# The opening of a two-layer encoder: the first four units multiply rows that are only scaled, and root and shift are put to their results

## The diff under test

All four first units now multiply rows that are only scaled. The lots are laid out anew: lots 0 to 3 hold the scales of two rows each, lots 4 to 7 the shifts of two rows each. The tokens are loaded two rows at a time between the lots, and the weights of units 0 and 1 stand before lot 1; `cond` comes after lot 7. The sum of squares moves between the rows of units 0 and 1, and the root is spread before unit 2. The products of the shift with the raw weights of four units (`shift_sums`) stand within unit 2. DVE multiplies the four results by the root, shift is added in the silu and in the product, and the finished rows are made while unit 3 releases the scaled ones, for unit 4 on. Units 4 to 7 are peeled out of the loops in part. The 32 waking matmuls become 16, 14 and 7 in three places, and GpSimd begins its table loads after the raw weights of unit 5 have arrived, no longer after those of unit 3.

```diff
--- before.py
+++ after.py
...
-LAG = 3
-WAKE = 32
+WAKE = (16, 14, 7)
...
-            for j in range(KD // 2):
+            def tokens(j):
                 e.dma_start(x[:, 2 * j:2 * j + 2, :], a["x"][:, 2 * j:2 * j + 2, :]).then_inc(x_in[j].sem, 16)
-            e.dma_start(ident_q[:, :], a["ident_q"]).then_inc(consts_in.sem, 16)
-            for t, src in ((eps, "eps"), (ident, "ident"), (ada_b, "ada_b"), (final_g, "final_g")):
-                e.dma_start(t[:, :], a[src]).then_inc(consts_in.sem, 16)
-            e.dma_start(norm_g[:, :, :], a["norm_g"]).then_inc(consts_in.sem, 16)
...
-                            for j in range(4):
-                                if j < 2:
-                                    ada_lot(j)
-                                elif j == 2:
-                                    for lot in range(2, ADA_LOTS):
-                                        if lot == 4:
-                                            e.dma_start(cond[:, :], a["c"].broadcast_to([P, KD * P]))\
-                                                .then_inc(cond_in.sem, 16)
-                                        ada_lot(lot)
+                            tokens(0)
+                            ada_lot(0)
+                            for t, src in ((ident_q, "ident_q"), (eps, "eps"), (ada_b, "ada_b")):
+                                e.dma_start(t[:, :], a[src]).then_inc(consts_in.sem, 16)
+                            e.dma_start(norm_g[:, :, :], a["norm_g"]).then_inc(consts_in.sem, 16)
+                            for j in range(2):
                                 load(0, 0, j, a[name + "_in"][j], KD)
+                            tokens(1)
+                            ada_lot(1)
+                            for t, src in ((ident, "ident"), (final_g, "final_g")):
+                                e.dma_start(t[:, :], a[src]).then_inc(late_in.sem, 16)
+                            for j in range(2, 4):
+                                tokens(j)
+                                ada_lot(j)
+                            for j in range(2, 4):
+                                load(0, 0, j, a[name + "_in"][j], KD)
+                            for lot in range(4, ADA_LOTS):
+                                ada_lot(lot)
+                            e.dma_start(cond[:, :], a["c"].broadcast_to([P, KD * P])).then_inc(cond_in.sem, 16)
...
-            e.wait_ge(arrived[3].sem, 16)
+            e.wait_ge(arrived[1].sem, 16 * 2)
...
-            def first_pair(l, n, banks, s):
...
+            def shift_sums(units):
+                for j in range(0, units, 2):
+                    for k in range(KD):
+                        for h in range(4):
+                            c0 = k * P + HALF * h
+                            mm = e.matmul(PS[32 * h:32 * h + 32, 7, j * HALF:(j + 2) * HALF]
+                                          .rearrange("p (a n) -> p a n", a=2),
+                                          mod[:, k:k + 1].broadcast_to([P, 32]), raw[:, j:j + 2, c0:c0 + HALF],
+                                          start=(k == 0), stop=(k == KD - 1), skip_group_check=True)
+                mm.then_inc(shift_mm.sem, 1)
+            def wake(count):
+                for _ in range(count):
+                    e.matmul(PS[:, 3, 0:P], ones_mean[:, :], ones_mean[:, :], start=True, stop=True)
+            def opening_units(banks):
+                def row_there(k):
+                    e.wait_ge(yh_done.sem, k + 1)
+                    e.wait_ge(yl_done.sem, k + 1)
+                def rows(j, ks):
+                    unit(0, j, j, KD, banks[j], uh, ul, row_there if j < 2 else None, ks, j == 3)
+                first_sums(0)
+                wake(WAKE[1])
+                rows(0, range(0, 2))
+                rows(1, range(0, 2))
+                first_sums(1)
+                wake(WAKE[2])
+                rows(0, range(2, 4))
+                first_sums(2)
+                rows(1, range(2, 4))
+                first_sums(3)
+                rows(0, range(4, 6))
+                e.wait_ge(ssq_done.sem, ssq_done.at(0, 6))
+                token_sums(ssq[:, :], True, False)
+                e.wait_ge(sq_done.sem, sq_done.at(0, 8))
+                mm = token_sums(sq[:, 1, :], False, True)
+                mm.then_inc(norm_mm.sem, 1)
+                rows(1, range(4, 6))
+                rows(0, range(6, 8))
+                rows(1, range(6, 8))
+                e.wait_ge(consts_in.sem, 16 * 4)
+                e.wait_ge(late_in.sem, 16 * 2)
+                e.wait_ge(rstd_done.sem, rstd_done.at(0, 1))
+                spread()
+                first_sums(4)
+                rows(2, range(0, 3))
+                first_sums(5)
+                first_sums(6)
+                first_sums(7)
+                rows(2, range(3, 5))
+                e.wait_ge(first_mods.sem, ADA_LOTS // 2)
+                shift_sums(4)
+                rows(2, range(5, 8))
+                rows(3, range(0, 8))
...
-                            first_pair(l, l * UNITS + n0, (0, 2), s)
-                            in_unit(0, 2)
+                            opening_units((0, 2, 1, 3))
...
-                        in_unit(0, 3)
-                    with e.Fori(1 - half, F // 2) as i:
+                            in_unit(0, 3)
...
-            for _ in range(WAKE):
-                e.matmul(PS[:, 3, 0:P], ones_mean[:, :], ones_mean[:, :], start=True, stop=True)
-            e.wait_ge(consts_in.sem, 16 * 6)
-            norm(0, 0)
+            wake(WAKE[0])
+            e.wait_ge(cond_done.sem, 1)
...
+            def scaled_row(k):
+                e.wait_ge(first_scale.sem, k // 2 + 1)
+                e.activation(uh[:, k, :], x[:, k, :], ACT.Identity, scale=scale_eff[:, k:k + 1], bias=eps[:, 2:3])\
+                    .then_inc(yh_done.sem, 1)
+            def shifted_row(k):
+                if k < KD - 1:
+                    e.wait_ge(row_used.sem, k + 1)
+                else:
+                    multiplied(0, 3)
+                e.wait_ge(t_done.sem, k + 1)
+                e.wait_ge(first_mods.sem, k // 2 + 1)
+                e.activation(uh[:, k, :], xn[k][:, :], ACT.Identity, bias=mod[:, k:k + 1]).then_inc(uh_done.sem, 1)
+            def first_silu(p):
+                e.wait_ge(first_out.sem, 2 * p + 1)
+                e.wait_ge(shift_done.sem, 4)
+                e.activation(silu_s[:, p, :], silu_s[:, p, :], ACT.Silu, bias=shift_out[:, 2 * p:2 * p + 1])\
+                    .then_inc(silu_done.sem, 1)
+            def first_hh(p):
+                e.wait_ge(h_done.sem, h_done.at(0, p + 1))
+                e.activation(hh[:, p, :], h32[:, p, :], ACT.Copy).then_inc(hh_done.sem, 1)
+            squares(range(0, 2))
+            split(0, 0, 0, 0, KD)
+            e.wait_ge(consts_in.sem, 16 * 4)
+            scaled_row(0)
+            scaled_row(1)
+            split(0, 0, 0, 1, KD)
+            squares(range(2, 4))
+            scaled_row(2)
+            scaled_row(3)
+            squares(range(4, 8))
+            for k in range(4, KD):
+                scaled_row(k)
             e.activation(warm[:, 0:1], eps[:, 0:1], ACT.Sqrt)
             root(0, 0)
-            def first_row(k):
-                e.wait_ge(first_mods.sem, 2 * k + 2)
-                e.wait_ge(xn_done.sem, k + 1)
-                if k >= 4:
-                    e.wait_ge(ul_done.sem, k - 3)
-                e.activation(uh[:, k, :], xn[k][:, :], ACT.Identity, scale=scale_eff[:, k:k + 1], bias=mod[:, k:k + 1])\
-                    .then_inc(uh_done.sem, 1)
-                e.activation(first_t[k % 4], xn[k][:, :], ACT.Identity, scale=scale_eff[:, k:k + 1],
-                             bias=mod[:, k:k + 1]).then_inc(t_done.sem, 1)
-            split(0, 0, 0, 0, KD)
-            first_row(0)
-            first_row(1)
-            split(0, 0, 0, 1, KD)
-            for k in range(2, KD):
-                first_row(k)
-                if k == 5:
-                    e.wait_ge(cond_in.sem, 16)
-                    e.activation(cond[:, :], cond[:, :], ACT.Silu).then_inc(cond_done.sem, 1)
+            split(0, 0, 0, 2, KD)
+            e.wait_ge(rstd_mm.sem, 1)
+            e.activation(gate_hold[:, :], PS[:, 6, :], ACT.Copy).then_inc(first_root.sem, 1)
+            split(0, 0, 0, 3, KD)
             e.sem_inc(mods_done.sem, 1)
+            e.wait_ge(cond_in.sem, 16)
+            e.activation(cond[:, :], cond[:, :], ACT.Silu).then_inc(cond_done.sem, 1)
+            shifted_row(0)
+            first_silu(0)
+            for k in range(1, 5):
+                shifted_row(k)
+            split(0, 1, 0, 0, KD)
+            shifted_row(5)
+            first_hh(0)
+            shifted_row(6)
+            shifted_row(7)
+            first_silu(1)
+            split(0, 1, 0, 1, KD)
+            first_hh(1)
...
+            add_square(0, -1, 1)
+            e.wait_ge(consts_in.sem, 16 * 4)
...
+                scales = k < ADA_LOTS // 2
+                d = 2 * (k % (ADA_LOTS // 2))
```

(161 more changed lines are left out.)

29 lines of the change are left out of this document (11 added, 18 removed).

## The program it belongs to

```
cond = silu(c)
for l in range(2):
    sh1, sc1, g1, sh2, ... = split(cond @ ada_w[l] + ada_b[l], 9)
    h = (x * rsqrt(mean(x*x) + 1e-6) * ffn1_norm_g[l]) * (1 + sc1) + sh1
    gate, up = split(h @ ffn1_w_in[l], 2)        # 1024 x 5632
    x = x + 0.5 * g1 * ((silu(gate) * up) @ ffn1_w_out[l])
    ... token mixing with sh2, sc2, g2; a second feed-forward with sh3, sc3, g3
final rmsnorm
```

## Where the time went without the edit

| what | value |
| --- | --- |
| median of the runs | 2326.06 us |
| the profiled execution, its own time | 2327.99 us |
| its span in the trace | 2326.3 us |
| PE busy | 2302.5 us (99%) |
| PEld, DVE, ACT, POOL busy | 80%, 55%, 37%, 5% |
| granted TensorE clock, mean | 0.995 |
| chain that ended last | PE 93%, DVE 3%, ACT 1%, issue 1%, DMA 1% |

### Profiler output for the unedited kernel

One profiled execution on the slowest core, in us unless ns is written; L12 is line 12 of the kernel. 1 busy time (PEld: TensorE's weight loads), 2 busy tenths in 40 slices (PEclk: granted clock), 3 DMA queues, 4 the chain that ended last, 5 costly groups with the idle time before them and its releaser, 6 DMA issues.

```text
span 2326.3 us, 37275 instructions
## 1 busy us (share of the span) xinstructions
PE 2302.5 (99%) x14356; PEld 1872.5 (80%) x14356; DVE 1284.4 (55%) x1860; ACT 852.4 (37%) x1277; POOL 113.7 (5%) x220
## 2 busy tenths in 40 slices
PE   8999999999999999999999999999999999999998
PEld 6888888777778888888878888887777788888887
DVE  4554556786457664433475545577756576443334
ACT  5231224542455543223342212345225555331222
POOL 1000000020000000000000000101000000000000
PEclk8999999999999999999999999999999999999999
DMA  8564563353334344433245645623332353453231
GB/s 317 193 211 154 178 204 125 100 145 96 99 114 151 112 136 153 145 99 104 95 135 189 209 138 196 212 96 106 116 102 91 118 178 95 148 170 101 90 113 60
DMA packets 96182, 325.38 MB, mean 140 GB/s; under 512 B 12904, under 2 KB 15624, under 8 KB 95040
## 3 DMA queue, kind: packets, MB, share of 16 engines
q1 hardware_dynamic: 57936, 215.56, 28.5%
q0 software_dynamic: 23760, 82.48, 11.3%
q10 hardware_dynamic: 14368, 25.70, 3.1%
HBM read 306.34 MB, written 14.73 MB: 138 GB/s over the span
## 4 chain that ended last, share of the span: by engine, by line
PE 93%; DVE 3%; ACT 1%; issue 1%; DMA 1%; SPq 0%; DVEq 0%; POOL 0%; ACTq 0%; POOLq 0%
PE PS L566 81%; PE PS L1187 4%; PE PS L895 1%; DVE h L1898 1%; PE PS L581 0%; PE PS L1135 0%; PE PS L1161 0%; PE PS L604 0%; DVE wl L1652 0%; DVE t_buf L1925 0%; DMA ada<-in_ada_first_dram 0%; PE PS L1170 0%; PE PS L886 0%; ACT wh L1264 0%; DMA ada_raw<-in_ada_w_dram 0%
## 5 line engine op out<-in xcount | busy, mean ns | idle before, releaser
L1652 DVE TENSOR_TENSOR wl<-raw,wh 128x1024 fp32r<-128x1024 f32 (+2 forms) x360 | 466.1, 1295 | 775.0 <-ACT wh L1264 774.3
L566 PE MATMUL PS<-uh,wh 128*128 128x512 f32 x2176 | 860.8, 396 | 3.5 <-DVE wl L1652 2.1
L566 PE MATMUL PS<-ul,wh 128*128 128x512 f32 x2176 | 847.9, 390 | 0.0
L566 PE MATMUL PS<-uh,wl 128*128 128x512 f32 x2176 | 847.9, 390 | 0.0
L1264 ACT ACTIVATE wh<-raw 128x1024 fp32r<-128x1024 f32 (+2 forms) x360 | 402.3, 1118 | 869.2 <-PE PS L566 851.4
L566 PEld LDWEIGHTS PS<-uh,wh 128*128 128x128 f32 x2176 | 408.3, 188 | 99.9 <-issue 7.4
L566 PEld LDWEIGHTS PS<-uh,wl 128*128 128x128 f32 x2176 | 408.5, 188 | 86.5
L566 PEld LDWEIGHTS PS<-ul,wh 128*128 128x128 f32 x2176 | 408.8, 188 | 80.7
L566 PE MATMUL PS<-hh,wh 128*128 128x512 f32 x726 | 283.1, 390 | 0.0
L566 PE MATMUL PS<-hl,wh 128*128 128x512 f32 x726 | 282.5, 389 | 0.0
L566 PE MATMUL PS<-hh,wl 128*128 128x512 f32 x726 | 282.5, 389 | 0.0
(11 more groups left out here) (302 smaller groups left out, 1663.5 us busy)
## 6 DMA issues: line engine op xcount, KB each, us to landing
raw<-in_ffn_in_dram SPq DMA_DIRECT2D x176, 512.0 KB, 3.6
ada_raw<-in_ada_w_dram POOLq DMA_DIRECT2D x144, 512.0 KB, 3.9
raw<-in_mix_in_dram SPq DMA_DIRECT2D x88, 512.0 KB, 3.6
raw<-in_ffn_out_dram SPq DMA_DIRECT2D x32, 768.0 KB, 4.3
raw<-in_ffn_out_dram SPq DMA_DIRECT2D x32, 640.0 KB, 3.9
g_in<-gates_dram ACTq DMA_DIRECT2D x48, 256.0 KB, 3.1
ada<-in_ada_first_dram SPq DMA_DIRECT2D x8, 1024.0 KB, 16.5
raw<-in_mix_up_dram SPq DMA_DIRECT2D x16, 512.0 KB, 3.6
```

Source lines behind the costliest of these rows:

```text
L566: mm = e.matmul(PS[:, bank, :], w[:, j % 2, k * P:(k + 1) * P], v[:, k, :], start=(k == 0 and w is wh and v is xh), stop=(k == K - 1 and w ...
L1652: TTo(wl[:, j % 2, 0:K * P], raw[:, j, 0:K * P], wh[:, j % 2, 0:K * P], ALU.subtract)\
```

## On the chip

Change in run time: +0.35%.

The changed kernel takes 2333.2 us, the median of 6 runs (2330.94 to 2333.98), against 2325.27 us for the kernel before (6 runs, 2322.61 to 2326.2). The ratio is 1.0035, with a 95% interval of 1.0022 to 1.0048: slower by 7.9 us, where 6 us faster was forecast. The traced execution took 2330.94 us, with a span of 2329.0 us. It is the quickest of the six, and the traced one of before, 2327.99 us, is slower than the six timed beside it, so the two traces lie only 3 us apart. The mean granted clock was 0.998 in the traced execution of the changed kernel and 0.995 or 0.996 in the five others, which have no trace.

The account below looks back on a forecast made before the run. DMA queues bound the opening, TensorE what follows. 11.4 us won, less a 2.4 us wait at unit 4 and about 3 us of DVE backlog, gave 6 us gained: 2320.0 us, range 2314.0 to 2325.5.

Parts of the forecast that it names:

- the backlog on DVE: Behind unit 4, DVE's postponed products and four ada sums before unit 6's split give back about 3 us more.
- the gain of the opening: TensorE's idle time in the opening is won: units 0 to 3 end near 48.3 us, 11.4 us earlier.
- The step that held: unit 4: Unit 4's low weights, on DVE behind finished rows 0 to 4, come near 50.6 us: a wait of 2.4 us.
- lots or rows at the slow pace: Risk of eating more gain: a lot took 1.86 us at 26 us and 1.03 at 29.
- The other side that was named: Slow pace and gaps on the path, DVE's backlog after unit 4 holding two or three units more: 2331 us; chance 0.05.
- gaps on the path: Risk of eating more gain: gaps like the 2.13 us of "issue" at 35.84 us.

## Looking back

### Why the prediction was wrong

**The main cause.** The change made the kernel slower because its opening puts four ada sums (DVE's sums of products of `ada_raw` weights with `cond`, which prepare the modulation of later stages; they are done in pairs) one behind the other in DVE's order, ahead of the split of unit 6's weights, with only two buffers for the weights. Before, DVE did one pair for every two units. Now the first pair's weights land late, the second pair can't be loaded until the first is summed, DVE stands still meanwhile, and TensorE waits 7.05 us for the split, with a granted clock of 0.66 in the stretch from 70 to 80 us. With the same sums spread so that two pairs never meet, and nothing else changed, the kernel took 2324.58 us against 2333.2 us: 8.6 us less, which is the whole of the 7.9 us that had been lost. With the sums moved to the end of the first loop as a block, three pairs in a row, a wait of 7.24 us came up there and nothing was won (2334.72 us).

GpSimd begins its loads later since the change. That alone does not account for the loss: with its gate put back alone the kernel still took 2333.08 us, and the late gate alone in the kernel before left that at 2325.6 us. How the 7.05 us divide is not settled. In the trace DVE waits 3.95 us for the first pair, which the late gate delays, and 1.76 us for the second; in the one traced execution with the early gate TensorE's wait was 3.28 us, but the median of that kernel did not move.

**The step that failed first: the backlog on DVE.** The prediction had named four ada sums before unit 6's split and priced the delay that they and the postponed products make there at about 3 us. They are 4.9 us of busy time, but from 61.1 us, when DVE was ready for them, to 73.71 us, when it reached the split, 12.6 us passed. The term that was put at nothing is the arrival of the weights: 4.4 to 7.8 us from issue to landing on the chain of the trace, the first pair issued late and the second only once its buffers had been read. In place of 3 us it cost 7.05 us and 2.2 us behind it. The latter comes from two marks: at the start of unit 6 the changed kernel is 4.6 us behind (75.07 us against 70.50 us), and at the next common one, the 72 matmuls at 416.48 us before and 423.24 us after, it is 6.8 us behind. These 2.2 us are the lower clock behind the wait: the first eleven matmuls of unit 6 take 4.65 us there, in place of 2.50 us before. From that mark to the last long run of matmuls (1972.38 us before, 1975.79 us after) the changed kernel regains 3.4 us in the traces, most of it by two gaps that only the trace before has: 1.07 us before 523.94 us and 1.64 us before 1828.04 us, in which TensorE waits for nothing that the profile shows.

The kernel before showed the price already. At the opening of layer 1 its four ada sums stand nearly the same way, with one split between the pairs; DVE waits 3.70 us for the last of them and TensorE 1.62 us for the split behind it (first DVE's row, then TensorE's):

```profile
...
1209.12 1.23 DVE L1731 SCALAR_TENSOR_TENSOR ada_raw<-ada_raw,cond 128x1024 f32<-128x1024 f32 x1 [3.70 <-DMA ada_raw<-in_ada_w_dram]
...
1211.55 0.50 PE L566 MATMUL PS<-uh,wh 128*128 128x512 f32 x1 [1.62 <-DVE wl L1652]
...
```

**The step that was too hopeful: the gain of the opening.** It was said that behind lot 7, at 36 us, only its sums, five rows of unit 2, the shift sums and unit 3 would be left, 12.0 us of work, that the four units would end near 48.3 us, and that 11.4 us would be won by then. The price of each of these pieces held: the sums of three lots took 2.82 us, the shift sums 1.97 us. The lots came in time too. But TensorE was not where the sum had it. At 36.27 us it began lot 4's sums, and had those of lots 5 to 7 and all eight rows of unit 2 still before it, with one gap of 1.08 us: 18.6 us in all. It was not DMA bound any more, but late. The rows had stood behind the chain from each lot's sums by DVE and ACT to the next scaled row (18.4 to 20.9 us and 28.0 to 29.5 us), and behind a gap of 1.54 us at 26.07 us within lot 3's sums. The last matmul of unit 3 starts at 54.47 us, against 59.39 us before: 4.9 us earlier, not 11.4 us.

**The step that held: unit 4.** Its wait for the finished rows and the split was put at 2.4 us and is 2.01 us in the trace. So the changed kernel begins unit 4 at 56.87 us, 2.75 us ahead of the kernel before (59.62 us), and loses that and more at unit 6.

**What is left of the gain, with the block undone, is nothing that can be measured:** ratio 0.9997 (0.9988 to 1.0007). In the trace of that kernel unit 4 starts at 60.01 us, since TensorE ran from 30 to 37 us at half its full clock, which cost 3.0 us against the trace of the changed kernel, and from about 61 to 64 us once more, which cost 1.6 us. It leaves the first loop 2.3 us behind the kernel before (418.75 against 416.48 us), and its span is the shorter one at the end (2324.4 against 2326.3 us) mostly by the two gaps of the trace before that are named above. The prediction had named the slow pace as a risk ("lots or rows at the slow pace") without a price in the sum. Waking matmuls in the hole ahead of it raised the mean clock and left the time where it was, 2324.67 us; what the rest of the gain would take stays open. Open as well is why the early gate took 2.9 us more than the late one once the sums were spread, if it did.

**The other side that was named** was slower code for another mix of reasons: both slow pace and gaps on the path, and a backlog behind unit 4, 2331 us. Its mechanism behind unit 4 was the right one, with the backlog again counted as work and not as a chain through two buffers; that it came within 2.2 us of the measured 2333.2 us is in part luck. It had a chance of 0.05.

### What to carry to other kernels

When work with a small ring of buffers is moved in an in-order engine's queue, price it by the reload of the ring, not by its busy time: two uses of the same buffer closer together than a load takes from issue to landing make the engine stand, and everything behind it too. Look for a place in the kernel before where the same order stands already, and read the price there. A chain of waits that points at a late start (here GpSimd's tables) names one link, which need not be what decides the time; putting that link back alone is the cheap test, and here the median stayed where it was. A trace is one execution: the one with that link put back was 5.3 us quicker than its kernel's median. And where several small waits add up in an opening, count where the busiest engine is when the last transfer lands, not only what is left behind that transfer.

### What the runs showed of the hardware that was not expected

With the sums spread, after a stretch in which TensorE was busy 0.26 of 2 us (26 to 28 us) and 1.33 of 2 us (28 to 30 us), the granted clock fell to the lower of its two levels for nearly 7 us, though TensorE was busy throughout from 29.87 us. In the kernel after, with 0.46 and 1.32 us busy in the same stretches, it stayed at 1.00. So nearly the same hole costs 3 us in one execution and nothing in another. The idle 2.0 us before unit 4, too, were followed by the lower clock with the sums spread (0.50 from 62 to 64 us) and not in the kernel after (1.00 from 50 to 70 us).

Every trace of the changed kernels has a gap within the 64 matmuls of one lot's sums, for which TensorE waited on nothing that the profile shows: 1.54 us after the change, 1.54 to 1.89 us in the other runs, all near 26 us and while the DMA engines were full. The kernel before has one of 2.13 us at 35.84 us. The DMA view of 24 to 30 us of the kernel after has a packet of the queue that brings instructions:

```profile
...
DMA packets 406, 2.54 MB, mean 424 GB/s; under 512 B 45, under 2 KB 45, under 8 KB 148
...
q1 hardware_dynamic: 405, 2.53, 102.2%
q8 instruction: 1, 0.02, 1.1%
...
```

The Trainium skill, "Runtime: NRT & Kernel Launch", section "Instruction fetch mechanics", says that instructions come in blocks by a DMA queue of the sequencer's own and that crossing into the next block is mostly hidden. The place of the gap would agree with such a block arriving late behind 424 GB/s of other traffic. Against it stands that the kernel before has such a packet between 24 and 30 us as well and no gap there, and the profile does not say which engine's instructions a packet brings. No run here took the traffic away, so this is argued and not shown.
